# The first pair of gate and up blocks as four plain units, in a hybrid encoder step

### Which function is being tuned?

```python
def rmsnorm(x, g):
    x32 = x.astype(jnp.float32)
    y = x32 * lax.rsqrt(jnp.mean(x32 * x32, axis=-1, keepdims=True) + EPS)
    return (y * g.astype(jnp.float32)).astype(x.dtype)

def swiglu(h, wg, wu, wd):
    return (jax.nn.silu(h @ wg) * (h @ wu)) @ wd

    hp = hp + 0.5 * swiglu(rmsnorm(hp, norm_ffn1[l]), w_ffn1_gate[l], w_ffn1_up[l], w_ffn1_down[l])
```

### Which lines change?

The first pair (blocks 0 and 1, 256 gate and 256 up columns) is now multiplied as four plain units of 128 columns with the eight plain normalised tiles, held as high and low parts in `hh` and `hl`. Units 0 and 1 take tiles in the order `FIRST_PAIR` as they land. The combinations for the later blocks are made meanwhile in two buffers (`ev` and `tk`) instead of four (`zf4`). Loads are reordered, six multiplications with no use for the result go ahead, the squares are partly added in pairs on VectorE (6 operands of the sums instead of 8), the sums follow the pair, and the norm factor and both block ends of the pair come inside block 2, the low part of its hidden tile inside block 3.

```diff
+FIRST_PAIR = ([(0, 0), (0, 1), (1, 0), (1, 1), (0, 2), (1, 2), (0, 3), (1, 3)]
+              + [(u, kk) for u in (2, 3) for kk in range(4)])
...
+            sp.dma_start(raw[0][:, :], gate_up1[0, 0, 0, 0]).then_inc(raw_loaded[0], 16)
             for n, k in enumerate(PAIRED[1:]):
+                sp.dma_start(x[:, k, :], x_rows[:, k, :]).then_inc(x_loaded[k], 16)
                 if n == 1:
...
+                    sp.dma_start(raw_y[0][:, :, :], gate_up1[0, 0, 0, 1].rearrange("p (t c) -> p t c", t=2))\
                         .then_inc(y_loaded[0], 16)
+            sp.dma_start(raw[1][:, :], gate_up1[0, 0, 1, 0]).then_inc(raw_loaded[1], 16)
+            sp.dma_start(raw_y[1][:, :, :], gate_up1[0, 0, 1, 1].rearrange("p (t c) -> p t c", t=2)).then_inc(y_loaded[1], 16)
...
+            def first_pair():
+
+                for _ in range(6):
+                    pe.matmul(first_banks[3][:, 1, 0:HALF], ones[:, :], restart[:, 0:HALF], start=True, stop=True)
+                there = [(x_lo, 1), (y_lo, 1), (x_lo, 2), (y_lo, 2)]
+                for u, kk in FIRST_PAIR:
+                    if kk == 0:
+                        pe.wait_ge(*there[u])
+                    if u == 0:
+                        pe.wait_ge(zp_lo, 2 * kk + 2)
+                    for k in (kk, kk + 4):
+                        for n, (w, z) in enumerate(((first_hi[u], hh), (first_hi[u], hl), (first_lo[u], hh))):
+                            for a in range(2):
+                                mm = pe.matmul(first_banks[u][:, a, 0:HALF], w[:, k * P:(k + 1) * P],
+                                               z[:, k, a * HALF:(a + 1) * HALF],
+                                               start=(k == 0 and n == 0), stop=(k == KT - 1 and n == 2))
+                    if kk == 3:
+                        mm.then_inc(first_done, 1)
+                pe.wait_ge(first_kept, 2)
+                stats(0)
...
+                        if b == 2 and p == "a11":
+                            pe.wait_ge(zb_lo, 4)
+                        elif b == 2 and p == "s1":
+                            pe.wait_ge(rms_ready, 2)
+                        elif b == 2 and p == "s2":
+                            pe.wait_ge(zt_lo, 4)
```

ScalarE's and VectorE's order in the opening, and VectorE's in blocks 2 and 3:

```diff
+            def first_copy(u):
+                act.wait_ge(first_done, u + 1)
+                if u == 0:
+                    act.wait_ge(zt_lo, 3)
+                act.activation(two(ev[:, u // 2, u % 2, :]), first_banks[u][:, :, 0:HALF], ACT.Copy).then_inc(first_kept, 1)
...
+            plain_hi(0)
+            plain_hi(4)
+            first_split(0)
+            plain_hi(1)
+            plain_hi(5)
+            first_split(1)
             stage(0, 0, gain)
+            plain_hi(2)
+            plain_hi(6)
             stage(0, 1, gain)
+            plain_hi(3)
+            plain_hi(7)
+            first_split(2)
             b_split(0, 0)
...
             b_split(0, 1)
+            t_split(0, 1)
+            first_split(3)
+            x_split(2)
             stage(0, 2, gain)
...
+            first_copy(0)
+            first_copy(1)
+            first_square(6)
+            first_square(7)
+            v_split(2)
+            q_split(2)
+            first_copy(2)
+            first_copy(3)
+            y_split(2)
...
                 if after is not None:
                     v_sums(after)
+                if b == 2:
+                    token_factor(0)
+                    block_end(0)
+                    block_end(1)
+                    dve.wait_ge(hid_made, 1)
+                elif b == 3:
+                    hidden_lo(1)
+                    dve.wait_ge(hid_ready, 1)
                 quads(b, 0)
...
+            plain_lo(0)
+            plain_lo(1)
+            first_split(0)
+            plain_lo(2)
+            plain_lo(3)
+            first_split(1)
             z_first(0, 0)
```

More of the change, by code:

```diff
@@ L126 @@
 AFTER_DOWN = FIRST_THREE + [("a22", kk) for kk in range(3)] + LAST_OF_THREE + [("s2", kk) for kk in range(4)] + REST
-FIRST_ORDER = ([(p, kk) for p in ("a11", "a12", "s1") for kk in range(3)] + [(p, 3) for p in ("a11", "a12", "s1")] + [("s2", kk) for kk in range(3)] + [("a22", kk) for kk in range(3)]
-               + [("s2", 3)] + [(p, kk) for p in ("s4", "s3") for kk in range(4)] + [("a22", 3)])
+FIRST_PAIR = ([(0, 0), (0, 1), (1, 0), (1, 1), (0, 2), (1, 2), (0, 3), (1, 3)]
+              + [(u, kk) for u in (2, 3) for kk in range(4)])
 def down_order(f):
@@ L276, in encoder_step @@
         rinv = sb("rinv", [P, NTT, B_HEADS])
-        first_squares = [ev[:, 1, n, :] for n in range(2)] + [tk[:, 1, n, :, :].rearrange("p a b -> p (a b)") for n in range(2)]
-        first_squares += [tmp[:, 0, :], tmp[:, 1, :], sil[:, :], sq_tmp[:, :]]
+        first_squares = [tmp[:, 0, :], tmp[:, 1, :], sil[:, :], sq_tmp[:, :], sq_acc[:, :], S[:, :], tmp[:, 1, :], sq_tmp[:, :]]
+        first_sums = [first_squares[n] for n in (0, 2, 4, 5, 6, 7)]
+        first_raw = [raw[0][:, :], raw_y[0][:, :, :].rearrange("p t c -> p (t c)"),
+                     raw[1][:, :], raw_y[1][:, :, :].rearrange("p t c -> p (t c)")]
+        first_hi, first_lo = [wh[0], yh, wh[1], yh], [wl[0], yl, wl[1], yl]
         unit_hi, unit_lo = wh + [yh], wl + [yl]
@@ L283, in encoder_step @@
         px = [ctx.enter_context(nc.psum_tensor(f"px{s}", [P, 2, 512], f32)) for s in range(2)]
+        first_banks = px + pu
         skew = nc.dram_tensor("skew", [DEPTH, B_HEADS, P, BAND], f32, kind="Internal").ap()
@@ L304, in sums_in @@
             layer, n = divmod(norm, 3)
+            if norm == 0:
+                return [half[:, 1, 0:HALF] for half in px]
             if n == 1 or norm == 3 * DEPTH:
@@ L327, in encoder_step @@
         sq_made = sem("sq_made")
+        sq_paired = sem("sq_paired")
+        zp_hi, zp_lo = sem("zp_hi"), sem("zp_lo")
+        first_done, first_kept = sem("first_done"), sem("first_kept")
         vec_loaded = sem("vec_loaded")
@@ L443, in staged @@
         def staged(f, kk):
-            if f == 2:
+            if f == 2 or f == 0 and kk % 2 == 0:
                 return ev[:, :, :, :].rearrange("p a b (c t) -> p (a b c) t", c=2)
+            if f == 0:
+                return tk[:, :, :, :, :].rearrange("p a b c t -> p (a b c) t")
             return zf4[:, kk, :, :]
@@ L499, in side_loads @@
             def side_loads(b, w):
[L501 to L508, removed]
+                sp.wait_ge(y_lo, b - 1)
+                sp.wait_ge(v_made, b - 1)
+                sp.dma_start(raw_y[b % 2][:, :, :], w[:, :, 0:SUB].rearrange("t p c -> p t c"))\
+                    .then_inc(y_loaded[b % 2], 16)
+                sp.wait_ge(q_lo, b - 1)
                 sp.dma_start(raw_q[b % 2][:, :], w[1][:, SUB:2 * SUB]).then_inc(q_loaded[b % 2], 16)
@@ L515, in ffn_loads @@
                         for mat in range(2):
-                            if f + i + mat:
+                            if f + i:
                                 block_loads(f * BLOCKS + 2 * i + mat, gate_up[layer, i, mat])
-                            if i > i0 or f + i == 0:
+                            if i > i0:
                                 side_loads(f * BLOCKS + 2 * i + mat, gate_up[layer, i, mat])
@@ L584, in ffn_sums @@
                         skews(f * B_HEADS + (0 if n < 2 * GROUPS[2][0] else 4))
-            for b in range(2):
-                sums(b, gate_up1)
             pool.wait_ge(ext_made, 2)
@@ L672, in _ @@
             pe.sem_inc(unit_done, 2)
+            pe.sem_inc(prod_done, 2 * len(PRODUCTS))
             def k_products(slot, k, hi, lo, first, last, out=None):
@@ L701, in stats @@
                     pe.wait_ge(sq_step, norm * SQ_ADDS)
-                squares = [sq_acc[:, :], sil[:, :]] if norm else first_squares
+                squares = [sq_acc[:, :], sil[:, :]] if norm else first_sums
                 for a in range(2):
                     for n, sq in enumerate(squares):
-                        if a == 0 and sq is not squares[0] or norm == 0:
-                            pe.wait_ge(sq_made, KT + norm if norm else n + 1)
+                        if norm == 0:
+                            pe.wait_ge(*((sq_paired, n + 1) if n < 2 else (sq_made, n + 3)))
+                        elif a == 0 and sq is not squares[0]:
+                            pe.wait_ge(sq_made, KT + norm)
                         mm = pe.matmul(sums_in(norm)[a], ones[:, :], sq[:, a * HALF:(a + 1) * HALF],
@@ L740, in block @@
                         pe.wait_ge(quad_made, 2 * (b - 1) + 2)
-                elif b >= 2:
+                elif b < 4:
+                    pe.wait_ge(first_kept, 2 * (b - 2) + 2)
+                else:
                     pe.wait_ge(quad_made, 2 * (b - 2) + 2)
-                for p, kk in (FIRST_ORDER, AFTER_MIXER, AFTER_DOWN, AFTER_MIXER)[f] if first else IN_ORDER:
+                for p, kk in (AFTER_DOWN if f == 2 else AFTER_MIXER) if first else IN_ORDER:
                     w_hi, w_lo, at = weights[p]
@@ L762, in block @@
                         if first and p == "s3":
```

(143 more changed lines are left out.)

### What does the profiler show before the change?

One profiled execution on the slowest core, in us unless ns is written; L12 is line 12 of the kernel. 1 busy time (PEld: TensorE's weight loads), 2 busy tenths in 40 slices (PEclk: granted clock), 3 DMA queues, 4 the chain that ended last, 5 costly groups with the idle time before them and its releaser, 6 DMA issues.

```text
span 2101.5 us, 38931 instructions
## 1 busy us (share of the span) xinstructions
PE 2056.6 (98%) x16332; PEld 2006.8 (95%) x16332; DVE 1395.7 (66%) x2019; ACT 983.9 (47%) x1536; POOL 142.0 (7%) x172
## 2 busy tenths in 40 slices
PE   5999999999999999999999999999999999999996
PEld 5999999999889999999999999999988899999996
DVE  6768577635546867658786775864545587685775
ACT  6535255332554635435563543542345565352551
POOL 1100000000210000000000000000020100000001
PEclk9999999999999999999999999999999999999998
DMA  6646463222314556645454654522231246454532
GB/s 184 159 143 166 136 166 102 97 71 66 122 55 128 147 146 167 175 118 158 127 146 127 166 154 114 158 82 84 81 127 62 79 123 161 130 158 124 162 100 72
DMA packets 99453, 265.10 MB, mean 126 GB/s; under 512 B 16336, under 2 KB 16384, under 8 KB 99280
## 3 DMA queue, kind: packets, MB, share of 16 engines
q1 hardware_dynamic: 75152, 200.65, 28.8%
q0 software_dynamic: 24128, 61.97, 15.1%
HBM read 255.28 MB, written 11.44 MB: 127 GB/s over the span
## 4 chain that ended last, share of the span: by engine, by line
PE 93%; DVE 4%; ACT 2%; issue 1%; DMA 0%; SPq 0%; DVEq 0%; ACTq 0%
PE pu L680 30%; PE pu L758 21%; PE px L758 20%; PE px L680 14%; PE px L933 2%; PE px L900 1%; PE px L911 1%; DVE S L1416 1%; PE px L805 0%; PE px L871 0%; DVE zl L1493 0%; PE pu L707 0%; PE px L707 0%; DVE wl L1446 0%; DVE wl L1437 0%
## 5 line engine op out<-in xcount | busy, mean ns | idle before, releaser
L1039 ACT ACTIVATE wh<-raw 128x1024 fp32r<-128x1024 f32 (+1 forms) x116 | 118.0, 1018 | 344.1 <-PE pu L680 229.3
L680 PE MATMUL pu<-zh,wh 128*128 128x272 f32 x1056 | 231.7, 301 | 2.5 <-DVE wl L1405 1.5
L680 PE MATMUL pu<-zh,wl 128*128 128x272 f32 x1056 | 219.2, 289 | 0.0
L680 PE MATMUL pu<-zl,wh 128*128 128x272 f32 x1056 | 218.6, 289 | 0.0
L1405 DVE TENSOR_TENSOR wl<-raw,wh 128x1024 fp32r<-128x1024 f32 (+2 forms) x140 | 163.0, 1165 | 48.9 <-ACT wh L1039 39.6
L680 PEld LDWEIGHTS pu<-zh,wh 128*128 128x128 f32 x1056 | 164.5, 189 | 23.2 <-issue 16.5
L680 PEld LDWEIGHTS pu<-zl,wh 128*128 128x128 f32 x1056 | 166.3, 189 | 0.0
L680 PEld LDWEIGHTS pu<-zh,wl 128*128 128x128 f32 x1056 | 165.8, 190 | 0.0
L577 POOL DMA_DIRECT2D raw_y<-in_gate_up x88 | 77.1, 876 | 1309.5 <-DMA raw_y<-in_gate_up 1309.5
L1067 ACT ACTIVATE wh<-raw 128x1024 fp32r<-128x1024 f32 x88 | 93.3, 1060 | 112.4 <-PE pu L758 38.9
L1437 DVE TENSOR_TENSOR wl<-raw,wh 128x1024 fp32r<-128x1024 f32 x88 | 107.7, 1223 | 57.4 <-ACT wh L1067 57.2
(11 more groups left out here) (280 smaller groups left out, 6398.1 us busy)
## 6 DMA issues: line engine op xcount, KB each, us to landing
raw<-in_gate_up SPq DMA_DIRECT2D x88, 512.0 KB, 4.3
raw_y<-in_gate_up SPq DMA_DIRECT2D x88, 512.0 KB, 3.8
raw_y<-in_gate_up POOLq DMA_DIRECT2D x88, 512.0 KB, 5.7
raw<-in_down SPq DMA_DIRECT2D x64, 512.0 KB, 3.7
raw<-in_w_in SPq DMA_DIRECT2D x50, 512.0 KB, 3.5
raw_q<-in_gate_up SPq DMA_DIRECT2D x88, 256.0 KB, 3.8
raw<-in_down SPq DMA_DIRECT2D x32, 384.0 KB, 3.5
raw<-in_w_out SPq DMA_DIRECT2D x16, 512.0 KB, 3.5
```

The lines of the kernel that those rows point to most:

```text
L680: mm = pe.matmul(out[:, a, 0:HALF], w[slot][:, k * P:(k + 1) * P], z[:, k, a * HALF:(a + 1) * HALF], start=(first and n == 0), stop=(last ...
L1039: act.activation(unit_hi[slot][0:rows, 0:columns], raw_of(("unit", U))[0:rows, 0:columns], ACT.Copy)\
```

### What were the times without the change?

| | |
|---|---|
| median of 3 runs | 2103.08 us (2102.97 to 2104.05) |
| the profiled execution's own time | 2103.41 us |
| its span | 2101.5 us |
| TensorE busy | 2056.6 us, 98% |
| VectorE busy | 1395.7 us, 66% |
| ScalarE busy | 983.9 us, 47% |
| chain that ended last | PE 93%, DVE 4%, ACT 2%, issue 1% |
| weight split, ScalarE, 128x1024 | mean 1.06 us (`wh<-raw`, L1067) |
| weight split, VectorE, 128x1024 | mean 1.22 us (`wl<-raw`, L1437) |

### What was expected?

TensorE, 98% busy, was taken to bound the kernel. A third block 10.7 us earlier, less 4.5 us given back in the fourth, made about -6 us: 2097 us, range 2092 to 2101.5.

### Faster or slower?

Run time stayed within half a per cent, down by 0.43%.

The changed kernel took 2095.15 us, the median of six runs (2093.9 to 2095.69), beside 2103.36 us for the kernel before (2102.43 to 2104.05). The medians differ by 8.2 us, or 0.4%. The ratio on record is 0.9957, with a 95% interval of 0.9946 to 0.9967; it is not simply the quotient of the two medians, which is 0.9961. Either way the changed kernel is a little faster, clear of the noise. The profiled execution took 2094.49 us, its span is 2092.8 us.

What follows compares the result with a forecast made beforehand.

Steps and rivals of the forecast that it cites:

- The work: TensorE in the first pair and sums: 24 more multiplications, +3.0 us; shorter sums of squares, -1.8 us; 1.2 us more work.
- The start: TensorE's first block: two normalised tiles and two splits must be there; start at 10.6 us instead of 14.03.
- The third block's start: Sums wait for two PSUM copies until about 38.5 us; with 5.3 sums and 1.5 clock, near 45.3, 10.7 us earlier.
- What is given back: Fourth block: y split behind VectorE's reciprocal and pair ends; 3 us of wait and 1.5 us of lower clock.
- The sum: Whole kernel: -10.7 + 4.5, about -6 us, giving 2097 us; faster by over 0.2% at 0.72.
- The feared end at 2107 us: Crowded ScalarE and VectorE queues hold up sums and fourth block 5 to 7 us more each; slower had chance 0.08.

### Why was the prediction right in sum and wrong in two of its terms?

The main cause of the 8.2 us is that TensorE starts on the first pair of blocks at 10.66 us instead of 14.03 and then does not wait until the pair is done, because plain tiles can be multiplied two by two as they land. In the kernel before, the first block waited 2.26 and 2.67 us for token combinations and for a weight split queued behind them, and 2.25 us more, by the trace, for the copy of its first product out of PSUM. With the pair held until all eight tiles were made, and nothing else changed, it started at 18.50 us, the third block came 9.6 us later, and the kernel took 2106.07 us beside 2104.95 us for the kernel before: the whole gain was gone. The load order was changed with the rest and was not tested alone. It did not bring the first two token tiles forward: the kernel before had both read by 6.9 us, the changed kernel at 8.4.

**The work.** It was forecast that the pair would need 192 multiplications for 168, 3.0 us more, and the sums of squares 5.3 us for 7.1, together 1.2 us more work. The trace has the pair in 24.3 us (10.66 to 34.97) and the sums in 5.4 us (35.65 to 41.05). This step held.

**The start.** 10.6 us was forecast, 10.66 measured, though other executions with the same opening started at 10.13 and 9.96. The forecast put the end of the pair near 36 us; 10.6 and 24.3 are 34.9, and 34.97 was measured. This slip did not enter the forecast time, which went by the later start of the sums.

**The third block's start: the sizes were off.** The forecast was 45.3 us, 10.7 earlier than before. It came at 41.05, 14.9 earlier. The step that was mis-sized is the one that let the sums wait until 38.5 us for two copies behind the token combinations in ScalarE's queue and then added 1.5 us for a fallen clock. ScalarE began these copies at 34.49 us and ended them at 35.60, the sums began at 35.65, TensorE had waited 0.52 us for them, and the clock stayed up. So the sums did follow these copies, but 2.9 us earlier than it had been added up. Of the 14.9 us, 3.4 are the earlier start, 6.5 are waits that went (2.26, 2.67 and 2.25 us before, 0.68 us from the pair to the sums now) and 6.4, the remainder, are half pace that went, with about 1 us of slow first starts behind the waits in it; 1.3 us more work is taken off.

**The clock.** The forecast had no term for the six multiplications ahead of the pair, though its full rate from the first start rests on them: without them 28 multiplications took 2.6 us more. The third block then began 2.1 us later and the kernel took 2097.2 us, an estimated 0.5 to 1.3 us more than the changed kernel would have taken beside it, which the intervals do not separate from nothing. Sixteen such multiplications ahead of the old first block changed nothing (2104.34 us beside 2104.95): its waits of 2.7 us remained, and the pace was half again behind the first of them. So most of the half pace went with the waits, and the multiplications ahead are a small part of the gain.

**What is given back: right mechanism, too small.** It was forecast that the reciprocal, the scaling, SiLU and the product of the first pair would come ahead of the fourth block's y split and cost 3 us of wait and 1.5 us of lower clock. The wait was 3.66 us and the half pace behind it 2.4 us (24 starts at 0.227 us instead of 0.126), about 6.1 us for 4.5, and 6.5 with the slower first starts. SiLU's table load, which the forecast named between them, was over at 49.20 us, while the reciprocal still ran, and cost nothing; what VectorE waited for was SiLU itself, 1.28 us. With the reciprocal put first and the two splits ahead of SiLU and the product, the same work took 2089.83 us, about 5.5 us less than the changed kernel, and the fifth block began 5.6 us earlier, 5.2 of it from the new order. So the loss is the order of the queues of VectorE and ScalarE, and not VectorE's load. Part of the remedy is that the reciprocal then runs in time in which VectorE had stood idle for 3.66 us; how much of the gain is that and how much the splits' place was not measured.

**The sum.** -10.7 + 4.5 was forecast, about -6 us and 2097 us. The traces have -14.9 + 6.5 = -8.4 at the fifth block, and 2095.15 us was measured. The two misses, 4.2 us and 2.0 us, partly cancel, so that the total came within 2 us is in part luck. The feared end at 2107 us needed both queues to be 5 to 7 us later, and nothing of the kind is in the trace.

### What carries over to other kernels?

At the start of a kernel, where data are still landing, a form with more arithmetic that can use each tile as it comes may beat a saving form that needs combinations: here 24 more multiplications (3.0 us) went with 16 us of earlier start, fewer waits and less half pace. Look at the queue behind such a gain for what has been moved there: a reciprocal and an activation that TensorE was not waiting for stood ahead of a split that TensorE waited for, and the same operations in another order gave 5.5 us. Where TensorE waits, look also for a copy out of PSUM that stands late in another engine's queue. Multiplications ahead gained nothing where a wait of 2.66 us followed, with the pace half again behind it, and spared 2.6 us of half pace at the start where the work behind them had no gap.

### What did the runs show of the hardware?

- In these traces the granted clock in the rows is not to be trusted ahead of its first change. In the kernel without the multiplications ahead, starts came at half pace from 10.13 to about 16.3 us, and yet the stretch is listed at 1.00:

```profile
10.50:15.00 4.50, 4.50 (x21) 4.50 (x21) 4.11 (x6) 4.50 (x8) 0.00 (x0) 1.00 1.04 419
```

  With the pair held, a fall had been recorded, and the same half pace is listed as such:

```profile
14.00:18.00 4.00, 0.00 (x0) 0.00 (x0) 3.97 (x8) 4.00 (x6) 0.00 (x0) 0.50 0.96 374
```

  The distance from start to start tells the pace in both. The Trainium skill ("TensorE: Matmul & The Clock Gate", section "Seeing it yourself") warns not to fully trust single clock events of a trace, and this agrees.

- The lower level costs these multiplications a factor of 1.8 and not 2: 0.227 us from start to start against 0.126.

- The fall can come behind a wait and not only in it. After the wait of 2.25 us in the kernel before, starts came at full pace from 30.43 to 31.13 us and at half pace from there to 34.48; after the wait of 3.66 us the pace was half at once. After waits of 0.52 and 0.92 us it stayed full.

- The same wait of 3.66 us leaves half pace for different lengths: 5.5 us in the changed kernel (58.69 to 64.2), about 3.1 us without the multiplications ahead (60.78 to 63.9). What sets the length is not shown here. Of the 2.1 us by which the kernel without them was behind at the third block, 1.0 us was so regained by the fifth; a difference of 1 us between such kernels should not be read as a cause.
